# The last two tiles of layer two's expert retrieval: 256 row gathers replaced by a dense sweep over all 16384 experts

## The chip, the cores and the metric

One NeuronCore of one Trainium2 chip runs the whole program. The metric is the device time of one launch in microseconds (us). All arithmetic is in f32.

## The reference, cut to what matters

The reference runs two layers over 640 tokens of width 1024 (512 prompt tokens, then 8 streams of 16 tokens). In each layer, after the token mixer, comes the retrieval of single-neuron experts ("peer"):

```python
v1, i1 = lax.top_k(s1, 16); v2, i2 = lax.top_k(s2, 16)     # 128 keys in each half, 8 heads
cand = (v1[..., :, None] + v2[..., None, :]).reshape(T, 8, 256)
sv, si = lax.top_k(cand, 16)
e = i1[si // 16] * 128 + i2[si % 16]                       # one of 16384 experts
g = jax.nn.softmax(sv, axis=-1)                            # 8 x 16 = 128 picks per token
act = jax.nn.gelu(jnp.einsum('td,tkd->tk', hx, u[ex])) * gx
out = jnp.einsum('tk,tkd->td', act, v[ex])
```

Then `x = x + g2 * out`, and after layer two a final RMSNorm closes the trunk. u and v are 16384 x 1024 in each layer. As each pick stands for one of all 16384 experts, the same output comes from a sum over all experts with a gate matrix that is zero where an expert wasn't picked.

## The kernel before

The 640 tokens are five tiles of 128 in each layer, so ten expert tiles, numbered 0 to 9 (5 to 9 are layer two). A tile has 128 units. One unit is one pick for each of 128 tokens and head slots: GpSimd issues one indirect DMA (L672) that brings 128 rows of 8 KB (u and v side by side, 1 MB together) into one of eight ring buffers. Units are handled in pairs, 64 to a tile. For a pair VectorE takes two dot products of 1024 elements with the token rows (`dots`, L2010); ScalarE takes the gelu (L1466), multiplies by the gates (L1470) and writes a small diagonal matrix for each unit (L1476); TensorE multiplies the v halves by it, four column groups at a time (`values`, L1098); and that frees the ring buffer (semaphore `used`) for the gather eight units on. After each quarter (or eighth) of a tile the sums are turned back and added to the state xT (L1484, L1112, L2024 to L2033), and new token rows are turned by TensorE (L1120) and copied (L1495).

The picks of a tile come from VectorE: `sum_up` (L1894 to L1874) finds the best 16 of 256 sums, `look_up` (L1905 to L1917) translates them to keys, `put` (L1926, L1928) writes the expert numbers, and at places 25 to 27 the softmax follows. For tiles 8 and 9 these 29 places lie beside the pairs of tiles 7 and 8 (`choice_at`, `choice`).

The order of all this is one list, PLAN: each item is a pair, or none, and the mixing steps (r, i) laid beside it. Every engine walks the list in order and waits on semaphores, so a step that waits holds back everything that stands behind it on its engine. `window` spreads steps over pairs by the costs in `share`. Regions 0 to 3 are the mixing stages; region 4 + t is the final norm of tile t (`final`, eight steps: square L1427, sum L1053, root L1430, reciprocal L1975, scaling L1980, transposes L1062, copies L1436, store L1440). In the list's last part stand the pairs 12 to 63 of tile 7 with nothing beside them, tile 8 with the finals of tiles 5, 6 and 7 beside it, tile 9 with the final of tile 8, nine closing items, and the final of tile 9 by itself.

Weights of the mixing stages come from the SP queue through four slots (`load`). A tile of weights is used by `project` (L685): eight matmuls that accumulate over 8 x 128 rows.

Of the kernel before, what the change touches and what calls it, by code (L numbers as in the profile page):

```python
# [34 lines left out]
SLOTS = 4  # L35
TILES_E = DEPTH * NT

# [77 lines left out]

def share(r, i):
    if r >= REGIONS:
# [26 lines left out]
def plan():  # L144
# [22 lines left out]
    def pairs_of(*tiles):  # L167
        return [(s, p) for s in tiles for p in range(PAIRS)]
# [15 lines left out]
    window(free[-2:] + pairs_of(last)[:12], steps_of(3)[half[3]:], 0, 12)  # L184
    window(pairs_of(*range(last, 9))[12:16 + PAIRS * (8 - last)], [], 0, 1)
    window(pairs_of(8)[16:], [(REGIONS + t, i) for t in range(3) for i in range(FINAL)], 0, 44)
    window(pairs_of(9), [(REGIONS + 3, i) for i in range(FINAL)], 9, 60)
    for p in range(9):
        out.append(((TILES_E, p), []))
    for i in range(FINAL):  # L190
        out.append((None, [(REGIONS + 4, i)]))
    return out
# [20 lines left out]
def loads_in(r, i):  # L213
# [16 lines left out]
       "mod_main": 1, "mod_row": 1, "mod_sum": 1, "mod_add": 1}  # L230
CONSTS = 14
WRITTEN = DEPTH * 192
# [7 lines left out]
def within(s):  # L240

    return sum(1 for u in range(s + 1) if same_group(u))


def choice_at(t):


    return PAIRS * (t - 1) + {1: 30, 3: 14, 4: -20, 6: 30, 8: 16, 9: 16}.get(t, 8)

# [55 lines left out]
def build(nc, a):  # L305
    ctx = ExitStack()
    with ctx:
        def sb(name, shape, dt=F32):
            return ctx.enter_context(nc.sbuf_tensor(name, shape, dt))

        def sem(name):
            return ctx.enter_context(nc.semaphore(name))
# [56 lines left out]
        stream_of = sb("stream_of", [P, STREAMS])  # L369
        iota16 = sb("iota16", [P, TOPK])  # L370
        wdt = sb("wdt", [P, KT * HEADS])
        histT = sb("histT", [P, 18, 24])
# [130 lines left out]
        mod_slab = ring[:].rearrange("p n c -> p (n c)").rearrange("p (s c) -> p s c", s=4)  # L503
        fin_sq, fin_rs, fin_y = room(0, KT, P), room(1024, P), room(2048, D)

        with nc.Block() as block:
            @block.sync
            def _(sp):
# [115 lines left out]
                for _ in ahead:  # L624
                    pass

            @block.gpsimd
            def _(pool):
# [10 lines left out]
                put(pool.memset(cT[:], 0.0))  # L639
                put(pool.iota(iota16[:], [[1, TOPK]], base=0, channel_multiplier=0, allow_small_or_imprecise_dtypes=True))  # L640
                pool.wait_ge(consts, n)
                put(pool.affine_select(out=ident[:], in_=ident[:], compare_op=ALU.is_equal, fill=0.0, base=0,
# [34 lines left out]
            def _(pe):  # L677
# [366 lines left out]

                def final(t, i):
                    if i == 1:
                        pe.wait_ge(F["sq"], t + 1)
                        if t:
                            pe.wait_ge(F["mean"], t)
                        else:  # L1050
                            pe.wait_ge(S["p0"], chosen(REGIONS))
                        for k in range(KT):
                            last = pe.matmul(bank(7)[:, 0:P], ones[:], fin_sq[:, k, :], start=k == 0, stop=k == KT - 1)  # L1053
                        last.then_inc(F["sum"], 1)
                    if i == 5:
                        pe.wait_ge(F["y"], t + 1)
                        if t:
                            pe.wait_ge(F["copied"], 2 * t)
                        else:
                            pe.wait_ge(S["q_taken"], REGIONS * PER["q_taken"])  # L1060
                        for k in range(KT):
                            last = pe.transpose(bank(3, 2)[:, k * P:(k + 1) * P], hT[:, k, t * P:(t + 1) * P], ident[:])  # L1062
                        last.then_inc(F["turned"], 1)

                def mix(r, i):
                    if r >= REGIONS:
                        return final(r - REGIONS, i)
# [91 lines left out]
            def _(act):  # L1159
# [262 lines left out]
                def final(t, i):  # L1422
                    if i == 0:
                        act.wait_ge(E["o_read"], BLOCKS * (NT + t + 1))
                        if t:
                            act.wait_ge(F["sum"], t)
                        act.activation(fin_sq, xT[:, :, t * P:(t + 1) * P], ACT.Square).then_inc(F["sq"], 1)  # L1427
                    if i == 3:
                        act.wait_ge(F["mean"], t + 1)
                        act.activation(fin_rs, fin_rs, ACT.Sqrt).then_inc(F["root"], 1)  # L1430
                    if i == 6:
                        act.wait_ge(F["turned"], t + 1)
                        if t:
                            act.wait_ge(written, WRITTEN + 16 * t)
                        for half in range(2):
                            act.activation(fin_y[:, half * 512:(half + 1) * 512], bank(3 + half), ACT.Copy).then_inc(F["copied"], 1)  # L1436
                    if i == 7:
                        act.wait_ge(F["copied"], 2 * t + 2)
                        dst = a["y_prompt"].rearrange("o (t p) d -> p (o t) d", p=P)[:, t, :] if t < 4 else a["y_sample"].rearrange("b t d -> (b t) d")
                        act.dma_start(dst, fin_y).then_inc(written, 16)  # L1440

                def mix(r, i):
                    if r >= REGIONS:
                        return final(r - REGIONS, i)
# [53 lines left out]
                def pair(s, p):  # L1498
# [9 lines left out]
                    if place == 26:  # L1508
                        act.wait_ge(E["exp_in"], within(t - 1))
                        v = gates_of(t)  # L1510
                        act.activation(v, v, ACT.Exp).then_inc(E["exp_out"], 1)

# [10 lines left out]
                for e, steps in PLAN:  # L1523
                    for r, i in steps[:1]:
                        mix(r, i)
                    if e:
                        pair(*e)
                    for r, i in steps[1:]:
                        mix(r, i)
# [6 lines left out]
            def _(dve):  # L1536
# [432 lines left out]
                def final(t, i):  # L1969
                    if i == 2:  # L1970
                        dve.wait_ge(F["sum"], t + 1)
                        dve.tensor_scalar(fin_rs, bank(7)[:, 0:P], 1.0 / D, EPS, ALU.mult, ALU.add).then_inc(F["mean"], 1)
                    if i == 3:
                        dve.wait_ge(F["root"], t + 1)
                        st(dve.reciprocal(fin_rs, fin_rs))  # L1975
                    if i == 4:
# [4 lines left out]
                        ins.then_inc(F["y"], 1)  # L1981

                def mix(r, i):
                    if r >= REGIONS:
                        return final(r - REGIONS, i)
# [49 lines left out]
                def pair(s, p):  # L2035
# [8 lines left out]
                    t, place = choice(s, p)  # L2044
                    if t and place < 24:
                        m, piece = divmod(place, 6)
                        if piece < 2:
                            sum_up(t, 2 * m + piece)
                        elif piece < 4:
                            look_up(piece - 2)  # L2050
                        elif piece == 4:
                            put(t, 2 * m)
                            st(dve.tensor_copy(gate_of(t, 2 * m), sums[:]))
                    if place == 25:
                        settle()
                        v = gates_of(t)
                        st(dve.tensor_copy(den8.unsqueeze(3), v[:, :, :, 0:1]))
                        settle()
                        dve.tensor_tensor(v, v, b16(den8, TOPK), ALU.subtract)\
                           .then_inc(E["exp_in"], 1)  # L2060
                    if place == 27:
                        dve.wait_ge(E["exp_out"], within(t - 1))
                        gates(gates_of(t), den8)
                        dve.sem_inc(E["ready"], 1)

# [31 lines left out]
def layout(x):  # L2097
# [39 lines left out]
    arrays["keys"] = np.stack([x["peer_k1"], x["peer_k2"]], axis=1).transpose(3, 0, 1, 2).reshape(P, -1)  # L2137
    arrays["peer_uv"] = np.concatenate([x["peer_u"], x["peer_v"]], axis=-1)
    return {name: np.ascontiguousarray(v, np.float32) for name, v in arrays.items()}

# [17 lines left out]
```

## Time and profile before

| | |
|---|---|
| runs | 4451.35, 4452.58, 4458.94 us; median 4452.58 |
| profiled execution, span from first to last instruction | 4455.0 us |
| TensorE busy | 3178.2 us (71%) |
| VectorE busy | 2827.2 us (63%) |
| ScalarE busy | 1500.9 us (34%) |
| GpSimd busy | 1451.6 us (33%) |
| mean granted TensorE clock | 0.810 of 2.4 GHz |
| HBM read | 1597.63 MB, of it 1342.26 MB by the gathers' queue |

The profiled execution has no time of its own beside the span; it is set against the runs as it stands. In the profile a busy time counts an engine's instructions without the time between them. One f32 matmul of the program appears as two MATMUL records and two LDWEIGHTS records. A row of a stretch ends with the granted clock, the share of the 16 DMA engines and what they moved.

### The profile page before, as it was taken

How to read it: one execution, taken by the hardware profiler on the slowest of the kernel's cores; microseconds unless marked ns; L12 is line 12 of the kernel's file. 1: busy time of each engine (PE TensorE's matmuls, PEld its weight loads, DVE VectorE, ACT ScalarE, POOL GpSimd, SP SyncE). 2: the span in 40 equal slices, each digit the busy share in tenths (PEclk: the TensorE clock that was granted, in tenths of full speed). 3: DMA queues.
4: the chain of work that ended last, by engine and by line, in shares of the span. 5: the costliest groups of instructions: out<-in, count | busy, mean ns of one | idle time of the engine just before them, and what ended most of it. 6: DMA issues, size and time to landing. Idle time of an engine off the chain costs nothing.

```text
span 4455.0 us, 62120 instructions
## 1 busy us (share of the span) xinstructions
PE 3178.2 (71%) x22716; PEld 1871.3 (42%) x22716; DVE 2827.2 (63%) x6601; ACT 1500.9 (34%) x4719; POOL 1451.6 (33%) x1298
## 2 busy tenths in 40 slices
PE   7899966878998544599988758879987444444443
PEld 3456844555544322244566535555544221121111
DVE  2422178875458977786754797785459885585554
ACT  2125124445222222354632335363232222232222
POOL 0000023322332354444433334223332443444342
PEclk9999978889998756699999878889998655565555
DMA  8343478899999899999999999989998999999997
GB/s 340 128 155 124 134 300 346 345 340 349 400 419 369 352 408 419 396 393 400 413 418 418 412 386 388 371 340 403 417 407 344 358 421 419 421 419 420 421 421 331
DMA packets 285245, 1610.96 MB, mean 362 GB/s; under 512 B 61786, under 2 KB 66704, under 8 KB 117900
## 3 DMA queue, kind: packets, MB, share of 16 engines
q0 software_dynamic: 184320, 1342.26, 73.7%
q1 hardware_dynamic: 80656, 256.81, 15.5%
q10 hardware_dynamic: 19964, 7.91, 0.7%
q8 instruction: 180, 2.95, 0.3%
q14 instruction: 125, 1.02, 0.1%
HBM read 1597.63 MB, written 7.91 MB: 360 GB/s over the span
## 4 chain that ended last, share of the span: by engine, by line
DMA 26%; PE 23%; DVE 20%; ACT 6%; issue 4%; POOL 2%; ACTq 0%; SPq 0%; DVEq 0%; POOLq 0%
DMA ring<-in_peer_uv,units 25%; PE psum L685 15%; DVE ring L2010 8%; PE psum L1098 5%; POOL ring L672 2%; DVE both L1868 1%; ACT diag L1476 1%; PE psum L1120 1%; DVE best L1874 1%; DVE best L1867 1%; DVE best L1871 1%; DVE places L1867 1%; DVE places L1874 1%; DVE best L1864 1%; DVE sums_of L1871 1%
## 5 line engine op out<-in xcount | busy, mean ns | idle before, releaser
L672 POOL DMA_INDIRECT ring<-in_peer_uv,units x1280 | 1448.4, 1132 | 2967.5 <-PE psum L1098 2157.3
L2010 DVE SCALAR_TENSOR_TENSOR ring<-ring,hrow 128x1024 f32<-128x1024 f32 x1280 | 1539.2, 1223 | 878.7 <-DMA ring<-in_peer_uv,units 822.6
L1098 PE MATMUL psum<-ring,diag 128*32 128x256 f32 x10240 | 918.2, 490 | 997.0 <-ACT diag L1476 996.9
L685 PE MATMUL psum<-hT,wslot 128*128 128x384 f32 (+1 forms) x4192 | 1238.8, 451 | 16.0 <-DVE region L1765 6.3
L685 PEld LDWEIGHTS psum<-hT,wslot 128*128 128x128 f32 x4192 | 810.8, 198 | 421.4 <-issue 91.0
L1098 PEld LDWEIGHTS psum<-ring,diag 128*32 128x32 f32 x10240 | 327.3, 131 | 1520.6 <-ACT diag L1476 1183.2
L1466 ACT ACTIVATE gel<-hid 128x2 f32<-128x2 f32 x640 | 129.1, 202 | 1765.2 <-DVE ring L2010 1751.6
L685 PE MATMUL psum<-region,wslot 128*128 128x256 f32 (+1 forms) x1536 | 441.5, 442 | 4.7 <-ACT region L1360 3.6
L685 PEld LDWEIGHTS psum<-region,wslot 128*128 128x128 f32 x1536 | 290.1, 193 | 140.4 <-issue 26.0
L1476 ACT ACTIVATE diag<-pick,wgt 128x32 f32<-128x32 f32 x1280 | 331.5, 306 | 0.0
L1470 ACT ACTIVATE wgt<-gel,units 128x1 f32<-128x1 f32 x1280 | 307.3, 287 | 20.9
L1120 PE MATMUL psum<-ident,hT 128*32 128x128 f32 x3584 | 171.9, 352 | 128.2 <-ACT hrow L1495 128.2
L1120 PEld LDWEIGHTS psum<-ident,hT 128*32 128x32 f32 x3584 | 140.5, 144 | 172.9 <-issue 138.7
L1623 DVE SCALAR_TENSOR_TENSOR region<-region,vec 128x384 f32<-128x384 f32 (+1 forms) x144 | 81.0, 562 | 159.9 <-ACT region L1232 157.2
L1373 ACT ACTIVATE region<-psum 128x256 f32<-128x256 f32 (+1 forms) x64 | 27.8, 434 | 309.5 <-PE psum L685 309.5
L2010 DVE DVE_READ_ACCUMULATOR ring<-ring,hrow 128x1 f32 x1280 | 105.1, 82 | 0.0
L1466 ACT ACT_TABLE_LOAD x64 | 82.1, 1283 | 1.1
L1763 DVE SCALAR_TENSOR_TENSOR region<-region,psum 128x384 f32<-128x384 f32 (+1 forms) x32 | 15.5, 485 | 98.4 <-ACT region L1317 98.4
L1839 DVE SCALAR_TENSOR_TENSOR region<-region,psum 128x256 f32<-128x256 f32 (+1 forms) x32 | 15.6, 486 | 95.3 <-PE psum L685 95.3
L1833 DVE SCALAR_TENSOR_TENSOR region<-region,psum 128x256 f32<-128x256 f32 (+1 forms) x32 | 15.6, 486 | 88.8 <-PE psum L685 52.5
L725 PE MATMUL psum<-ring,cT 128*32 128x512 f32 x384 | 47.9, 618 | 31.0 <-DMA ring<-in_w_modt 15.7
L1193 ACT ACTIVATE region<-psum 128x512 f32<-128x512 f32 x24 | 14.3, 597 | 154.0 <-PE psum L733 141.9
(258 smaller groups left out, 2807.7 us busy)
## 6 DMA issues: line engine op xcount, KB each, us to landing
wslot<-in_w_tiles SPq DMA_DIRECT2D x360, 512.0 KB
ring<-in_w_modt SPq DMA_DIRECT2D x24, 2048.0 KB, 8.6
ring<-in_peer_uv,units POOLq DMA_INDIRECT x1280, 13.7
wslot<-in_w_gate SPq DMA_DIRECT2D x32, 128.0 KB
region<-in_states_t SPq DMA_DIRECT2D x16, 256.0 KB, 12.5
region<-in_states_n SPq DMA_DIRECT2D x16, 256.0 KB, 11.6
out_new_ssd_sample<-region ACTq DMA_DIRECT2D x16, 256.0 KB, 19.6
xT<-in_x_t SPq DMA_DIRECT2D x1, 2560.0 KB, 8.9
```

What stands on the lines that cost most here:

```text
L672: pool.indirect_dma_start(ring[:, n, :], None, table, bass.IndirectOffsetOnAxis(ap=units[:, s % 2, block, 0, quad:quad + 1].bitcast(U32), ...
L685: last = pe.matmul(out, wslot[:, n % SLOTS, k * P:(k + 1) * P], src(k), start=k == 0, stop=k == KT - 1)
L1098: last = pe.matmul(psum[c * BLOCK:(c + 1) * BLOCK, block % 2, block // 2 * 256:(block // 2 + 1) * 256], diag[:, n, :], ring[:, n, D + c * ...
L1120: last = pe.matmul(out[c * BLOCK:(c + 1) * BLOCK, :], v, ident[:], start=True, stop=True)
L1466: act.activation(gel[:, v], hid[:, v], ACT.Gelu_apprx_tanh).then_inc(E["gelu"], 1)
L1470: act.activation(wgt[:, c:c + 1], gel[:, c:c + 1], ACT.Copy, scale=units[:, s % 2, block, 1, quad + u:quad + u + 1])\
L1476: act.activation(diag[:, pick % RING, :], pick32[:], ACT.Copy, scale=wgt[:, pick % 16:pick % 16 + 1])\
L1623: st(dve.scalar_tensor_tensor(y, x[:, k:k + NY], w(k), y, ALU.mult, ALU.add))
L1867: st(dve.max_index(places[:, i, 0:8], vals[:, i, 0:8], src[:, i, :]))
L1871: st(dve.max(vals[:, i, 8:16], work[:, i, :]))
L1874: st(dve.max_index(places[:, i, 8:16], vals[:, i, 8:16], work[:, i, :]))
L2010: dve.scalar_tensor_tensor(out=ring[:, n, 0:D], in0=ring[:, n, 0:D], scalar=1.0, in1=hrow[:, e % 2, :], op0=ALU.mult, op1=ALU.mult, accum_ ...
```

## The change

Tiles 8 and 9 (layer two's last 128 prompt tokens and the 128 stream tokens) no longer have gathers. In their place:

- The constants get a 128-wide iota. The list's last part is written anew: beside pairs 12 to 45 of tile 7 stand the finals of tiles 5 and 6, the picks of tiles 8 and 9 (58 places) and 64 build groups; beside pairs 46 to 63 and the nine closing items stand the first 60 steps of a dense sweep; the other 70 steps stand without pairs, with the final of tile 7 between them; then come one step that adds the results, and the finals of tiles 8 and 9 three places apart.
- A build group makes the gates of four tokens. VectorE compares key numbers with the iota (one instruction, 1024 elements to a partition); ScalarE multiplies one of the halves by the gates (four instructions, 128 x 128); TensorE multiplies the two one-hot matrices (four matmuls, 128 x 128 by 128 x 128: for each token a 128 x 128 matrix of gates over the experts); ScalarE copies 512 columns to a stage of 16 tokens, and SP stores each stage (1 MB) in HBM. There are two buffers of each.
- A dense step j handles 128 experts: eight matmuls (128 x 128 by 128 x 256 tokens) give the hidden values, ScalarE takes the gelu (128 x 256), VectorE multiplies by the gates (128 x 256), and two steps later eight more matmuls (the same shape) accumulate into four PSUM banks. SP loads 1 MB of experts for each step into six slots, four of them ahead, and 1 MB of gates for every eight steps in runs of 512 bytes.

In PLAN:

```diff
+    tail = pairs_of(last)[12:]
+    early = [(REGIONS + t, i) for t in range(2) for i in range(FINAL)]
+    choices = [(CH, i) for i in range(2 * CH_STEPS)]
+    builds = [(BU, i) for i in range(GROUPS)]
+    beside = 34
+    window(tail[:beside], early + choices + builds, 0, beside)
+    rest = tail[beside:] + [(TILES_E, p) for p in range(9)]
+    dense = [(DE, j) for j in range(KEYS + LAG)]
+    window(rest, dense[:60], 0, len(rest))
+    for n, step in enumerate(dense[60:]):
+        out.append((None, [step]))
+        if 10 <= n < 10 + 2 * FINAL and n % 2 == 0:
+            out.append((None, [(REGIONS + 2, (n - 10) // 2)]))
+    out.append((None, [(DE, KEYS + LAG)]))
```

SyncE, behind all weight loads:

```diff
+                for j in range(AHEAD):
+                    expert_tile(j)
+                for g in range(DTOK // STAGE):
+                    sp.wait_ge(*dense("read", (g + 1) * STAGE // GROUP))
+                    sp.dma_start(gate_rows[:, g, :], stage[g % 2].rearrange("p e t -> p (e t)")).then_inc(gates_out[g % 2], 16)
+                for n in range(2):
+                    sp.wait_ge(*stage_out(DTOK // STAGE - 2 + n))
+                for c in range(2):
+                    gate_chunk(c)
+                for j in range(AHEAD, KEYS):
+                    if j >= DSLOTS:
+                        sp.wait_ge(*dense("used", j - DSLOTS + 1))
+                    expert_tile(j)
...
```

TensorE:

```diff
+                def gate_group(i):
+                    pe.wait_ge(*dense("gated", i + 1))
+                    if i >= 2:
+                        pe.wait_ge(*dense("read", i - 1))
+                    for t in range(GROUP):
+                        last = pe.matmul(bank(5 + i % 2)[:, t * KEYS:(t + 1) * KEYS], hot[:, i % 2, 1, t, :], hot[:, i % 2, 0, t, :],
+                                         start=True, stop=True)
+                    last.then_inc(Dn["built"][0], 1)
...
+                def experts(j):
+                    if j < KEYS:
+                        pe.wait_ge(*slab(j))
+                        if j:
+                            pe.wait_ge(*dense("gelu", j))
...
+                        for k in range(KT):
+                            last = pe.matmul(bank(7)[:, 0:DTOK], dslot[:, j % DSLOTS, k * P:(k + 1) * P], hT[:, k, TT - DTOK:TT],
+                                             start=k == 0, stop=k == KT - 1)
+                        last.then_inc(Dn["hidden"][0], 1)
+                    if 0 <= j - LAG < KEYS:
+                        n = j - LAG
...
+                        pe.wait_ge(*dense("act", n + 1))
+                        for k in range(KT):
+                            last = pe.matmul(bank(3, 4)[:, k * DTOK:(k + 1) * DTOK], dslot[:, n % DSLOTS, D + k * P:D + (k + 1) * P],
+                                             hidden[:, n % 4, :], start=n == 0 and k % 2 == 0, stop=n == KEYS - 1, skip_group_check=True)
+                        last.then_inc(Dn["used"][0], 1)
```

ScalarE:

```diff
+                def gate_group(i):
+                    act.wait_ge(*dense("hot", i + 1))
+                    for t in range(GROUP):
+                        v = hot[:, i % 2, 0, t, :]
+                        ins = act.activation(v, v, ACT.Copy, scale=pickT[:, 2, i * GROUP + t:i * GROUP + t + 1])
+                    ins.then_inc(Dn["gated"][0], 1)
+                    if i:
+                        read_group(i - 1)
...
```

VectorE:

```diff
+                def gate_group(i):
...
+                    if i >= 2:
+                        dve.wait_ge(*dense("built", i - 1))
+                    shape = [P, 2, GROUP, KEYS]
+                    dve.tensor_tensor(hot[:, i % 2], iota128[:].unsqueeze(1).unsqueeze(1).to_broadcast(shape),
+                                      pickT[:, 0:2, i * GROUP:(i + 1) * GROUP].unsqueeze(3).to_broadcast(shape), ALU.is_equal).then_inc(Dn["hot"][0], 1)
...
+                def experts(j):
+                    if j < KEYS:
+                        c = j // CHUNK_E
+                        dve.wait_ge(*chunk_in(c))
+                        dve.wait_ge(*dense("gelu", j + 1))
+                        v = hidden[:, j % 4, :].rearrange("p (g t) -> p g t", t=STAGE)
+                        dve.tensor_tensor(v, v, gchunk[:, c % 2, :, j % CHUNK_E, :], ALU.mult).then_inc(Dn["act"][0], 1)
```

## Rows read from the trace of the kernel before

**Rows 1.** The page's 40 slices of the span: busy tenths, granted clock, DMA.
```profile
PE   7899966878998544599988758879987444444443
DVE  2422178875458977786754797785459885585554
PEclk9999978889998756699999878889998655565555
GB/s 340 128 155 124 134 300 346 345 340 349 400 419 369 352 408 419 396 393 400 413 418 418 412 386 388 371 340 403 417 407 344 358 421 419 421 419 420 421 421 331
```

**Rows 2.** Stretches: length, busy PE, PEld, DVE, ACT, POOL, clock, DMA, GB/s.
```profile
3531.00:4436.00 905.00, 393.77 (x3890) 168.15 (x3882) 543.20 (x1049) 240.35 (x968) 375.73 (x356) 0.56 1.01 417
...
3000.00:3250.00 250.00, 245.48 (x1465) 135.20 (x1454) 125.75 (x237) 78.38 (x260) 96.62 (x82) 0.99 1.01 410
```

**Rows 3.** Groups of VectorE by form, 3535 to 4455 us.
```profile
L2010 DVE SCALAR_TENSOR_TENSOR ring<-ring,hrow 128x1024 f32<-128x1024 f32 x357 | 435.0, 1225 | 355.2 <-DMA ring<-in_peer_uv,units 347.2 <-ACT hrow L1495 7.0
```

**Rows 4.** VectorE in order of time around pair 12 of tile 7.
```profile
3528.89 1.22 DVE L2010 SCALAR_TENSOR_TENSOR ring<-ring,hrow 128x1024 f32<-128x1024 f32 x1
...
3530.04 1.22 DVE L2010 SCALAR_TENSOR_TENSOR ring<-ring,hrow 128x1024 f32<-128x1024 f32 x1
```

**Rows 5.** TensorE in order of time, 2708 to 2723 us, L685 with 256 columns.
```profile
2708.51 7.17 PE L685 MATMUL psum<-hT,wslot 128*128 128x256 f32 x32
2715.62 1.07 PE L1098 MATMUL psum<-ring,diag 128*32 128x256 f32 x16
2716.62 3.72 PE L685 MATMUL psum<-hT,wslot 128*128 128x256 f32 x16
```

**Rows 6.** Line 685 alone, 2700 to 2750 us: PE, PEld, clock, DMA.
```profile
2700.00:2750.00 50.00, 36.40 (x160) 29.82 (x160) 1.00 1.00 404
```

**Rows 7.** VectorE in order of time: a sum_up and the two look_ups.
```profile
3558.19 0.18 DVE L1894 CAST keyf<-best 128x32 f32<-128x32 uint32 x1
3558.28 0.42 DVE L1895 TENSOR_TENSOR both<-best 128x256 f32<-128x256 f32 x1
...
3561.10 1.22 DVE L2010 SCALAR_TENSOR_TENSOR ring<-ring,hrow 128x1024 f32<-128x1024 f32 x1
...
3563.40 0.17 DVE L1905 TENSOR_SCALAR parts<-places 128x32 uint32<-128x32 uint32 x1
...
3563.92 0.69 DVE L1911 TENSOR_TENSOR both<-partf,iota 128x512 f32<-128x512 f32 x1
...
3566.09 1.23 DVE L2010 SCALAR_TENSOR_TENSOR ring<-ring,hrow 128x1024 f32<-128x1024 f32 x1
```

**Rows 8.** ScalarE in order of time, 3899 to 3902 us.
```profile
3899.30 0.52 ACT L1476 ACTIVATE diag<-pick,wgt 128x32 f32<-128x32 f32 x2
3899.83 1.28 ACT L1430 ACT_TABLE_LOAD   x1
3901.13 0.31 ACT L1430 ACTIVATE region<-region 128x128 f32<-128x128 f32 x1
```

**Rows 9.** Groups of ScalarE by form, 3531 to 4455 us.
```profile
L1495 ACT ACTIVATE hrow<-psum 128x512 f32<-128x512 f32 x28 | 16.1, 575 | 0.0
```

**Rows 10.** All engines in order of time: the last final norm.
```profile
4433.93 1.22 DVE L2010 SCALAR_TENSOR_TENSOR ring<-ring,hrow 128x1024 f32<-128x1024 f32 x1 [1.22 <-DMA ring<-in_peer_uv,units]
...
4440.32 1.06 ACT L1427 ACTIVATE region<-xT 128x1024 f32<-128x1024 f32 x1 [1.76 <-DVE xT L2033]
...
4441.43 3.50 PE L1053 MATMUL psum<-region,ones 128*128 128x128 f32 x16 [2.13 <-ACT region L1427]
...
4446.62 2.19 DVE L1980 SCALAR_TENSOR_TENSOR hT<-xT,vec,region 128x128 f32<-128x128 f32 x8
...
4448.87 1.97 PE L1062 MATMUL psum<-ident,hT 128*128 128x128 f32 x8 [3.94 <-DVE hT L1980]
...
4451.98 0.34 ACTq L1440 DMA_DIRECT2D out_y_sample<-region  x1
```

More of the change, by code:

```diff
@@ L35 @@
 SLOTS = 4
-TILES_E = DEPTH * NT
+TILES_E = DEPTH * NT - 2
+DENSE = (TILES_E, TILES_E + 1)
+DTOK = 2 * P
+DSLOTS = 6
+AHEAD = 4
+CH, BU, DE = 100, 101, 102
+CH_STEPS = 29
+GROUP = 4
+LAG = 2
+GROUPS = DTOK // GROUP
+STAGE = 16
+CHUNK_E = 8
 FIRST, COUNT = (0, 3), (3, 2)
@@ L184, in plan @@
     window(free[-2:] + pairs_of(last)[:12], steps_of(3)[half[3]:], 0, 12)
[L185 to L191, printed above, removed]
+    tail = pairs_of(last)[12:]
[12 more added lines that the diff above has]
+    out.append((None, [(DE, KEYS + LAG)]))
+    for i in range(FINAL + 3):
+        for t, lag in ((3, 0), (4, 3)):
+            if 0 <= i - lag < FINAL:
+                out.append((None, [(REGIONS + t, i - lag)]))
     return out
@@ L329, in build, with dense, slab, chunk_in @@
         F = {n: sem("final_" + n) for n in ("sq", "sum", "mean", "root", "y", "turned", "copied")}
-        stepped = sem("dve_step")
+        slab_in = mod_in + [sem(f"slab_in_{s}") for s in range(4, DSLOTS)]
+        Dn = {"turned": (S["qturn"], 1), "picks": (U["c"], 1), "hot": (U["ax"], 1), "gated": (U["exp"], 2), "built": (S["dt_turned"], REGIONS),
+              "read": (S["late"], PH), "hidden": (S["mod_main"], 24), "gelu": (S["mod_row"], 24), "act": (S["mod_add"], 24),
+              "used": (S["mod_sum"], 24), "chosen": (E["ready"], sum(passes(t) for t in range(TILES_E))), "added": (E["o_read"], BLOCKS * TILES_E)}
+        gates_in = [loaded["hist"], loaded["wdt"]]
+        gates_out = [state_out[0], state_out[1]]
+        stepped = sem("dve_step")
+        def dense(name, n):
+            return Dn[name][0], Dn[name][1] + n
+        def slab(j):
+            return slab_in[j % DSLOTS], 16 * (j // DSLOTS + 1) + (96 if j % DSLOTS < 4 else 0)
+        def chunk_in(c):
+            return gates_in[c % 2], 16 * (DEPTH + c // 2 + 1)
+        def stage_out(g):
+            return gates_out[g % 2], 16 * (state_stores(DEPTH - 1, (7, 3)[g % 2]) + g // 2 + 1)
         def at(name, n, i=0):
@@ L1045, in final @@
                 def final(t, i):
+                    low, turn = fin_bank(t)
                     if i == 1:
@@ L1052, in final @@
                         for k in range(KT):
-                            last = pe.matmul(bank(7)[:, 0:P], ones[:], fin_sq[:, k, :], start=k == 0, stop=k == KT - 1)
+                            last = pe.matmul(bank(low)[:, 0:P], ones[:], fin_sq(t)[:, k, :], start=k == 0, stop=k == KT - 1)
                         last.then_inc(F["sum"], 1)
@@ L1061, in final, with choices @@
                         for k in range(KT):
-                            last = pe.transpose(bank(3, 2)[:, k * P:(k + 1) * P], hT[:, k, t * P:(t + 1) * P], ident[:])
+                            last = pe.transpose(bank(turn, 2)[:, k * P:(k + 1) * P], hT[:, k, t * P:(t + 1) * P], ident[:])
                         last.then_inc(F["turned"], 1)
+                def choices(i):
+                    n, place = divmod(i, CH_STEPS)
+                    if place == CH_STEPS - 1:
+                        pe.wait_ge(*dense("chosen", n + 1))
+                        if n:
+                            pe.wait_ge(*dense("picks", n))
+                        else:
+                            pe.wait_ge(F["mean"], 2)
+                        for w in range(3):
+                            last = pe.transpose(bank(7)[:, w * P:(w + 1) * P], flat[:, n, w, :], ident[:])
+                        last.then_inc(Dn["turned"][0], 1)
@@ L1065, in mix @@
                 def mix(r, i):
+                    if r >= CH:
+                        return {CH: choices, BU: gate_group, DE: experts}[r](i)
                     if r >= REGIONS:
@@ L1423, in final @@
                     if i == 0:
[L1424 to L1427, printed above, removed]
+                        if t < 3:
+                            act.wait_ge(E["o_read"], BLOCKS * (NT + t + 1))
+                        else:
+                            act.wait_ge(*dense("added", t - 2))
+                        act.activation(fin_sq(t), xT[:, :, t * P:(t + 1) * P], ACT.Square).then_inc(F["sq"], 1)
                     if i == 3:
@@ new lines, in read_group @@
+                def read_group(i):
+                    act.wait_ge(*dense("built", i + 1))
+                    g, q = divmod(i, STAGE // GROUP)
+                    if g >= 2 and q == 0:
+                        act.wait_ge(*stage_out(g - 2))
+                    act.activation(stage[g % 2][:, :, q * GROUP:(q + 1) * GROUP].rearrange("p e t -> p t e"),
+                                   bank(5 + i % 2).rearrange("p (t e) -> p t e", t=GROUP), ACT.Copy).then_inc(Dn["read"][0], 1)
+                def experts(j):
+                    if j < KEYS:
+                        act.wait_ge(*dense("hidden", j + 1))
+                        if j == 0:
+                            act.wait_ge(*dense("chosen", len(DENSE)))
+                        if j >= 4:
+                            act.wait_ge(*dense("used", j - 3))
+                        act.activation(hidden[:, j % 4, :], bank(7)[:, 0:DTOK], ACT.Gelu_apprx_tanh).then_inc(Dn["gelu"][0], 1)
@@ L1523, in _ @@
                 for e, steps in PLAN:
-                    for r, i in steps[:1]:
+                    first = sum(r < CH for r, _ in steps[:1])
+                    for r, i in steps[:first]:
                         mix(r, i)
@@ L1527, in _ @@
                         pair(*e)
-                    for r, i in steps[1:]:
+                    for r, i in steps[first:]:
                         mix(r, i)
@@ L1981, in final, with put_keys @@
                         ins.then_inc(F["y"], 1)
+                def put_keys(t, j):
+                    if j == 0:
+                        for h in range(passes(t - 2)):
+                            for block in range(1 if h else BLOCKS):
+                                dve.wait_ge(spread_of[t % 2][h][block], 16 * spreads(t - 2, h))
+                    for q in range(2):
+                        d = flat[:, t - DENSE[0], q, :].rearrange("p (r c) -> p r c", r=BLOCKS)
+                        st(dve.tensor_copy(d[:, j % BLOCKS:j % BLOCKS + 2, j // BLOCKS * TOPK:(j // BLOCKS + 1) * TOPK],
+                                           partf[:, q, :].rearrange("p (h k) -> p h k", h=2)))
@@ L2044, in pair @@
                     t, place = choice(s, p)
[L2045 to L2064, printed above, removed]
+                    if t:
+                        choose(t, place)
                 dve.wait_ge(loaded["vec"], 16)
```

121 lines of the change are left out of this document (113 added, 8 removed).

## The prediction

> **What bounds the kernel now.** I read the page's slices first, then the stretches, then VectorE's and TensorE's instructions in order of time. From slice 32 on the DMA moves some 420 GB/s while TensorE is busy four or five tenths at a clock near 0.55 [rows 1]. From 3531 to 4436 us the DMA engines are full (share 1.01, 417 GB/s), VectorE is busy 543 of 905 us, TensorE 394 [rows 2]; VectorE's idle time before the dot products, 355 us, ends nearly always with a gather's landing (347 us) [rows 3]. So this last part is bound by the gathers' bytes. The 357 dots that are left at 3535 us put the first of the last 360, pair 12 of tile 7, at 3528.89 us, and the last starts at 4433.93 [rows 3, 4, 10]: 905 us for 360 units, 2.51 us for one, which is 1.05 MB at 417 GB/s. In the middle of layer two, by contrast, TensorE is the bound: 245 of 250 us busy at clock 0.99 from 3000 to 3250 us [rows 2].
>
> Nothing ahead of pair 12 of tile 7 is changed but one iota in the setup and, in the queue of SP, work behind the last load. So the clock of this prediction starts at 3529 us, and 926 us of the profiled 4455.0 lie behind it. What the change must beat is these 926 us.
>
> **What goes.** 256 units at 2.51 us: 642 us of DMA time, and with it the turning of tiles 8 and 9. The picks and finals stay, but where they lay beside a DMA-bound stream at no cost, they now lie beside 34 pairs.
>
> **Dense sweep, the largest term.** A step has sixteen matmuls of 128 x 128 by 128 x 256, and 128 steps have 2048. The same shape stands at L685: 32 records, which are sixteen matmuls, start at 2708.51, and the next work starts at 2715.62 us, at clock 1.00: 7.11 us, 0.444 us each [rows 5, 6]. So 128 x 7.11 = 910 us of TensorE, whatever the other engines do. Is anything else the bound? DMA: 128 MB of experts and 16 MB of gates at 417 GB/s are some 360 us. ScalarE's gelu (128 x 256) and VectorE's product (128 x 256, 0.42 us by L1895 [rows 7]) are under 1 us of 7.1. The wait of the next hidden matmuls on the gelu (they share one bank) is covered by the eight matmuls of two steps ago, 3.55 us. If ScalarE is then still held by a pair's diagonals, which wait for two dots (2.30 us [rows 4]), it comes to product 0.4, dots 2.3, diagonals some 1.3, gelu 0.4: 4.4 us after the hidden matmuls before, where TensorE has 3.55 + 3.55 us and the pair's own values: no stall. Clock: with TensorE busy without a break it was granted 0.99 to 1.00 for 250 us [rows 2]; the sweep is as dense, so I take 1.00.
>
> Beside it on TensorE: the values of 36 units at 0.50 us (two units in 1.00 us between 2715.62 and 2716.62 [rows 5]), 18 us; turning rows and sums of what is left of tile 7, 4 us; the final of tile 7, half of 3.50 + 1.97 us (that row was at the low clock [rows 10]), 3 us. Sum 935 us. At the start the last stage has to be stored, and the first chunk of gates read back, before step 2 can use them: two transfers of 1 MB with their latency, some 18 us against 10.7 us of hidden matmuls; I take 8 us of wait (bounds 0 and 18).
>
> **Ahead of it: the 34 pairs.** Were they still bound by gathers they would take 68 x 2.51 = 171 us. VectorE has more than that:
> - Finals of tiles 5 and 6: all eight steps stand beside little more than one pair each, in order on every engine, so the chain is exposed: from 4440.32 to 4451.98 us, 11.7 us [rows 10]. Two, with the dots of two or three pairs between: 29 us for 2.5 pairs.
> - Picks: a sum_up is 2.91 us (3558.19 to 3561.10), a first look_up 2.69 (3563.40 to 3566.09), a second 2.17 (three instructions of 0.69 and their gaps) [rows 7]. For a tile 8 x 2.91 + 4 x (2.69 + 2.17) + 4 = 47 us, for two 94 us. 17.5 pairs of dots at 2.30 us: 40 us. Two softmaxes wait for ScalarE with a table load of 1.28 us each way [rows 8], and two turnings of the picks go VectorE, TensorE, ScalarE and back: 16 us. Two residuals: 2 us. Sum 152 us.
> - Builds: 64 groups beside 14 pairs. The comparison of 1024 elements: 0.42 at 256, 0.69 at 512 [rows 7], so 1.24 us at 1024. ScalarE: four products of 128 x 128; two of 128 x 32 take 0.52 and one of 128 x 128 takes 0.31 [rows 8]: 1.3 us; the copy of 512 columns 0.575 [rows 9]; with semaphores 2.0 us. TensorE: four matmuls with 128 columns, eight of which took 3.50 us at the low clock [rows 10]: 1.75 us, or 0.9 at full clock. With two buffers a group needs half of 1.24 + 1.3 + 1.75 + 0.25, 2.27 us, at the low clock, and 2.0 (ScalarE) at the full one: I take 2.15. A pair between groups puts its two dots in the way, 2.6 us with the waits. (64 x 2.15) + (14 x 2.6) = 174 us.
>
> Together 355 us. Lower bound: VectorE without a wait, 7 of finals, 94, 64 x 1.24 = 79, 34 x 2.30 = 78: 258 us. Upper: finals 40, picks 165, groups of 3.2 us and 4 us for a pair, 261: 466 us. I take 355, since each engine's row is sure and only the meshing is not. The gathers are off the path here: 171 us of bytes, with 16 MB of stores and 4 MB of experts added, 220 us.
>
> **End.** VectorE adds the results (eight instructions of 0.27, then 1024 elements twice, 5 us), and two finals follow, three places apart. They share the root's buffer and the output's buffer, so the second runs some 4 us behind the first: 22 us, where today 21 lie between the last dot's start and the end [rows 10].
>
> **Sum.** 3529 + 355 + 935 + 8 + 22 = 4849 us, 394 over the profiled 4455.0 and 8.8% over it. The median of the runs is 2.4 below the span, less than they differ among themselves, so I add nothing.
>
> The Trainium skill ("TensorE: Matmul & The Clock Gate", Back-to-back issue gap) gives a sustained spacing of about 81 ns at 128 columns and 131 at 512 for one pass; between these, 256 columns in four passes would be an estimated 0.39 us. By that the sweep would be 800 us and the sum 4739. The row of this very shape says 0.444 [rows 5], and the row decides.
>
> **Rivals.**
> 1. *The 34 pairs mesh perfectly.* VectorE is never kept waiting: 258 in place of 355 us, 4752. For it: VectorE already starts behind, dots back to back at 3528.89 [rows 4]. Against: two buffers and four engines in a ring.
> 2. *The builds are a ring, not a pipeline.* At the low clock, with stage stores that wait behind gathers (a stage's buffer comes free one stage later), a group costs 3.2 us and a pair 4: 87 us more, 4936.
> 3. *The sweep doesn't keep TensorE full.* A wait of 0.9 us in each of 128 steps (gelu or product late, clock low in between) adds 115 us: 4964. Against: the cover computed above.
> 4. *Columns don't set the spacing but weight loads do.* Those of L685 were busy 29.82 us for 80 matmuls, 0.373 each [rows 6]; 2048 x 0.071 = 145 us less: 4704. Against: that is also the floor only if the 256 columns hide behind it, and the spacing shown is 0.444.
> 5. *Not slower.* One mechanism: in a long run of equal matmuls f32 costs far less than at L685. The point from which it decides: 926 - 355 - 30 - 25 = 516 us for the sweep, 0.25 us a matmul; even with the 34 pairs at the gathers' pace (171 us) it is 700 us, 0.34 us, below the weight loads' own 0.373. At 0.34 and 171 us it would be 4455. Nothing in the rows speaks for it.
>
> **Chances.** Forecast 0.45, rival 1 0.20, rival 2 0.17, rival 3 0.12, rival 4 0.04, rival 5 0.02. The range 4735 to 4990 holds the forecast and rivals 1 to 3 with their spread, and leaves out rivals 4 and 5 and sums of two that add up. Under 0.2% a measurement can't tell a change from none. Only rival 5 is not slower: faster 0.01, same 0.01, slower 0.98.
>
> **What would show it.** In the profile after: the last dot before the first dense step near 3529 + 355 us; the groups' comparison x64 at 1.24 us; 2048 dense matmuls (4096 records) with TensorE over 95% busy at clock 1.00 for some 930 us; DMA near 190 GB/s there; sixteen matmuls in 7.1 us. It would be wrong in the main if a step took clearly less than 7 us, or if the stretch ahead of the sweep were near 171 us, as the gathers would set it.

## The result and the profile after

The changed kernel takes 4782.88 us (median of 4 runs, 4775.99 to 4789.47) against 4452.41 us (4 runs): ratio 1.0738, 95% interval 1.0723 to 1.0753. It is 330 us slower; 4849 had been forecast, with 4735 to 4990 as the range. The profiled execution is the lowest of the four, with a span of 4774.1 us.

The page's slices of the changed kernel (to set against [rows 1]):

```profile
PE   7899947879975446899876687998733699999998
...
DVE  2432478774479876866459887546988721100001
...
PEclk9999968889987667999997888999865999999999
...
GB/s 335 143 121 138 125 386 328 364 348 399 418 377 346 414 419 383 399 413 417 418 419 385 389 375 346 397 416 410 353 354 252 305 318 277 186 170 168 178 171 97
```

The end of the program has changed hands. In the last ten slices the DMA's 420 GB/s are gone; in the last eight TensorE is at eight or nine tenths with a granted clock of 9 tenths or more, and VectorE is at two tenths or less. The stretches say where the time is (columns as in [rows 2]); they are, row by row, the sweep beside pairs, the sweep alone, then the builds, the picks, and the finals of tiles 5 and 6 that lie ahead of it:

```profile
3835.94:4083.00 247.06, 244.99 (x1350) 204.08 (x1347) 49.81 (x97) 31.17 (x113) 26.20 (x28) 1.00 0.80 290
4083.00:4749.80 666.80, 666.80 (x3134) 584.74 (x3132) 49.01 (x115) 43.82 (x112) 0.00 (x0) 1.00 0.47 162
3681.65:3835.94 154.29, 104.54 (x866) 81.65 (x866) 108.84 (x124) 148.56 (x399) 37.55 (x30) 0.89 0.83 303
3542.00:3681.65 139.65, 43.55 (x470) 19.12 (x462) 127.82 (x341) 31.68 (x107) 37.43 (x37) 0.55 0.76 290
3517.67:3542.00 24.33, 14.16 (x124) 9.99 (x120) 13.71 (x33) 10.89 (x25) 7.55 (x7) 0.71 1.01 410
```

TensorE is busy 912 of the sweep's 914 us (3835.94 to 4749.80). In the picks it is VectorE, 128 of 140 us, in the builds ScalarE, 149 of 154 us. In none of them after the finals is the DMA full.

TensorE in order of time, once with a pair beside the sweep and once without:

```profile
4001.44 3.62 PE L1203 MATMUL psum<-best,region 128*128 128x256 f32 x16
4004.89 3.62 PE L1193 MATMUL psum<-hT,region 128*128 128x256 f32 x16
4008.34 3.62 PE L1203 MATMUL psum<-best,region 128*128 128x256 f32 x16
4011.89 1.07 PE L1242 MATMUL psum<-ring,diag 128*32 128x256 f32 x16
4012.89 3.72 PE L1193 MATMUL psum<-hT,region 128*128 128x256 f32 x16
4016.45 3.62 PE L1203 MATMUL psum<-best,region 128*128 128x256 f32 x16
```

From one group of eight matmuls to the next it is 3.45 us (4004.89 to 4008.34), 0.432 us a matmul; the group ahead of the values, whose matmuls have weights of 32 columns, takes 3.55 (4008.34 to 4011.89), and the one after them 3.56. The values themselves are the 1.00 us of [rows 5].

### The profile page after: what moved, and what is told of

It reads as the page before. It is cut to its first block, busy times and chain, and to the rows that moved or that the text cites. A ratio compares the mean times of both kernels' runs of the same rounds, so it can differ in the third digit from the quotient of the medians.

```text
span 4774.1 us, 65636 instructions
## 1 busy us (share of the span) xinstructions
PE 3857.8 (81%) x24754; PEld 2605.7 (55%) x24754; DVE 2639.2 (55%) x6273; ACT 1527.9 (32%) x4503; POOL 1186.7 (25%) x1043
## 4 chain that ended last, share of the span: by engine, by line
PE 40%; DVE 19%; DMA 11%; ACT 9%; issue 3%; POOL 1%; ACTq 0%; DVEq 0%; SPq 0%; POOLq 0%
PE psum L780 14%; DMA ring<-in_peer_uv,units 10%; PE psum L1203 9%; PE psum L1193 9%; DVE ring L2285 7%; PE psum L1242 4%; ACT wslot L1604 1%; DVE both L2063 1%; POOL ring L767 1%; ACT diag L1672 1%; ACT region L1617 1%; PE psum L1264 1%; DVE both L2110 1%; DVE partf L2112 1%; DVE both L2106 1%
## 5 line engine op out<-in xcount | busy, mean ns | idle before, releaser
L767 POOL DMA_INDIRECT ring<-in_peer_uv,units x1024 | 1183.3, 1156 | 2879.6 <-PE psum L1242 2108.5
L2285 DVE SCALAR_TENSOR_TENSOR ring<-ring,hrow 128x1024 f32<-128x1024 f32 x1024 | 1223.3, 1222 | 501.9 <-DMA ring<-in_peer_uv,units 452.9
L1242 PE MATMUL psum<-ring,diag 128*32 128x256 f32 x8192 | 666.4, 452 | 594.2 <-ACT diag L1672 594.1
L1242 PEld LDWEIGHTS psum<-ring,diag 128*32 128x32 f32 x8192 | 246.8, 122 | 953.4 <-ACT diag L1672 685.4
L1193 PE MATMUL psum<-hT,region 128*128 128x256 f32 x2048 | 464.8, 380 | 1.4 <-ACT best L1628 1.4
L1203 PE MATMUL psum<-best,region 128*128 128x256 f32 x2048 | 462.7, 379 | 0.1
L1193 PEld LDWEIGHTS psum<-hT,region 128*128 128x128 f32 x2048 | 387.2, 190 | 60.2 <-issue 8.5
L1203 PEld LDWEIGHTS psum<-best,region 128*128 128x128 f32 x2048 | 389.0, 190 | 53.3 <-issue 0.4
L1672 ACT ACTIVATE diag<-pick,wgt 128x32 f32<-128x32 f32 x1024 | 265.4, 306 | 0.0
L1180 PE MATMUL psum<-wslot 128*128 128x128 f32 x512 | 83.9, 315 | 48.7 <-ACT wslot L1604 48.7
```

The lines of the kernel that those rows point to most:

```text
L767: pool.indirect_dma_start(ring[:, n, :], None, table, bass.IndirectOffsetOnAxis(ap=units[:, s % 2, block, 0, quad:quad + 1].bitcast(U32), ...
L1180: last = pe.matmul(bank(5 + i % 2)[:, t * KEYS:(t + 1) * KEYS], hot[:, i % 2, 1, t, :], hot[:, i % 2, 0, t, :], start=True, stop=True)
L1193: last = pe.matmul(bank(7)[:, 0:DTOK], dslot[:, j % DSLOTS, k * P:(k + 1) * P], hT[:, k, TT - DTOK:TT], start=k == 0, stop=k == KT - 1)
L1203: last = pe.matmul(bank(3, 4)[:, k * DTOK:(k + 1) * DTOK], dslot[:, n % DSLOTS, D + k * P:D + (k + 1) * P], hidden[:, n % 4, :], start=n = ...
L1242: last = pe.matmul(psum[c * BLOCK:(c + 1) * BLOCK, block % 2, block // 2 * 256:(block // 2 + 1) * 256], diag[:, n, :], ring[:, n, D + c * ...
L1672: act.activation(diag[:, pick % RING, :], pick32[:], ACT.Copy, scale=wgt[:, pick % 16:pick % 16 + 1])\
```

## The experiments

The changed kernel's own two medians are 4782.88 and, on another chip (e8), 4778.79; e5, e6 and e7 ran on the chip of e8, e9 and e10 together on another.

**e1: the sweep in 16 bits.** The operands of the sweep are rounded from f32 to 16-bit floats on the chip, so this is no longer the f32 arithmetic of the other kernels. The edit in part:

```diff
+                                dve.tensor_copy(e16[:, m % N16, 0:D], dslot[:, m % DSLOTS, 0:D]).then_inc(in16["u"], 1)
...
+                        act.activation(e16[:, j % N16, D:2 * D], dslot[:, j % DSLOTS, D:2 * D], ACT.Copy).then_inc(in16["v"], 1)
...
-                            last = pe.matmul(bank(7)[:, 0:DTOK], dslot[:, j % DSLOTS, k * P:(k + 1) * P], hT[:, k, TT - DTOK:TT],
+                            last = pe.matmul(bank(7)[:, 0:DTOK], e16[:, j % N16, k * P:(k + 1) * P], h16[k // 4][:, k % 4, :],
```

To find room there are four slots of loads in place of six, and the first step waits for the last stage.

> The dense sweep's operands are rounded to 16-bit floats on the chip: VectorE copies each tile's u half, ScalarE its v half, the gated hidden values are written in 16 bits; the same 2048 matmuls of 256 columns then need one pass in place of four. Loads, gates, pairs and everything ahead stay. Theory (TensorE's columns alone set the sweep): a step falls from 6.91 us to what the loads allow, 1.18 MB at 417 GB/s, 2.8 us, so the last 68 steps fall from 470 to about 192 us and the 60 beside pairs from 435 to about 260; 4783 - 450 = about 4330, faster than the kernel before. Rival (the sweep is held by its own chain hidden, gelu, product, or by the expert loads): the step stays above 5 us, 4600 or more.

Measured: 4338.89 us (4 runs; about 4330 expected), 0.975 of the kernel before (0.972 to 0.978). Its sweep runs from 3853.4 to 4312 us, 459 in place of 914. It starts 21 us after the last comparison, where the changed kernel has 7: here VectorE rounds the tokens and the first tiles only once the first gates are back. The stretches of e1's sweep, its two halves:

```profile
3853.00:4083.00 230.00, 145.72 (x1192) 99.04 (x1193) 95.98 (x180) 89.79 (x197) 33.37 (x28) 0.82 1.00 390
4083.00:4312.00 229.00, 161.30 (x1239) 125.40 (x1238) 81.93 (x161) 104.55 (x156) 0.00 (x0) 0.91 0.99 373
```

And from its waits in the same stretch, who waited for whom (us in total, times, longest):

```profile
DVE region L2262 <- DMA region<-in_peer_tiles: 249.4, 108, 13.2
```

The DMA engines are full in both halves, VectorE waits for expert tiles and TensorE for VectorE. Where tiles had landed, TensorE looks like this:

```profile
4167.70 0.60 PE L1201 MATMUL psum<-both,region 128*128 128x256 f16 x4
4168.14 0.60 PE L1201 MATMUL psum<-stT,region 128*128 128x256 f16 x4
4168.58 1.04 PE L1212 MATMUL psum<-best,region 128*128 128x256 f16 x8
```

An f16 matmul is one record, and eight of them take 0.88 us (4167.70 to 4168.58), 0.109 each: a quarter of the 0.432 of f32. That is what "four passes" and "one pass" stand for here. So TensorE's f32 matmuls had set the sweep, and the loads are the next bound, as the theory said. The rival is out: the step stays far below 5 us. The second half's 1239 matmuls are some 76 steps in 229 us, 3.0 us each, and its DMA share is 0.99.

**e2: 128 columns in place of 256.**

```diff
-                            last = pe.matmul(bank(7)[:, 0:DTOK], dslot[:, j % DSLOTS, k * P:(k + 1) * P], hT[:, k, TT - DTOK:TT],
+                            last = pe.matmul(bank(7)[:, 0:P], dslot[:, j % DSLOTS, k * P:(k + 1) * P], hT[:, k, TT - DTOK:TT - P],
```

and likewise for the second eight. Tile 9's tokens are left out of the sweep by this, so its results are not those of the reference.

> All 2048 f32 matmuls of the sweep stream 128 columns in place of 256; the same weights are loaded. Tile 9's half of the tokens is left out of the sweep. Theory: columns set the spacing at 256 (0.432 us), and the two weight loads of 0.187 us are the next floor, so the spacing falls only to about 0.375 us, 117 us less: 4666. Rival: weight loads hide wholly behind whatever streams, the spacing halves to about 0.22 us, 430 us less: 4350. Second rival: weight loads set the spacing already, nothing changes: 4783.

Measured: 4392.19 us, ratio 0.9854 (0.9831 to 0.9877), 390 us less than the changed kernel: my theory (4666) missed, and the first rival (4350) is right. Its TensorE and its weight loads in order of time:

```profile
4249.79 1.95 PE L1193 MATMUL psum<-hT,region 128*128 128x128 f32 x16
4251.58 1.95 PE L1203 MATMUL psum<-best,region 128*128 128x128 f32 x16
4253.36 1.95 PE L1193 MATMUL psum<-hT,region 128*128 128x128 f32 x16
```

```profile
4251.47 1.87 PEld L1203 LDWEIGHTS psum<-best,region 128*128 128x128 f32 x16
4253.25 1.87 PEld L1193 LDWEIGHTS psum<-hT,region 128*128 128x128 f32 x16
```

Eight matmuls start every 1.79 us, 0.223 each, almost exactly half of 0.432. The sixteen weight loads fit in the same 1.87 us, though each is recorded with some 0.19 us: their records overlap, so the sum of their durations was no floor. Of the 428 us that 2048 x 0.209 would give back, 390 came: TensorE waited 17 us for expert tiles and 10 for the first product, and in this execution the sweep began at 3845.3 us, 9 later.

**e3: the pairs ahead of the sweep.** In PLAN:

```diff
-    window(rest, dense[:60], 0, len(rest))
-    for n, step in enumerate(dense[60:]):
+    window(rest, [], 0, len(rest))
+    for n, step in enumerate(dense, -60):
```

> One part of the change undone: the last 18 pairs of tile 7 and the nine closing items stand ahead of the sweep, not beside its first 60 steps. Theory: they then cost their gathers, 36 x 2.51 = 90 us and some 10 for the closing, and take off TensorE's path in the sweep the 25 us of their values and turnings: 75 us more, 4858. Rival (they share the sweep's bound, so laying them beside gains nothing): within 20 us of 4783.

Measured: 4844.85 us, 62 more than the changed kernel (expected 75). From the last comparison to the first dense matmul it is 98.4 us where the changed kernel has 7.4, and from the first to the last group of L1193 it is 878.8 in place of 903.2. The two e3 stretches:

```profile
3833.00:3931.00 98.00, 39.61 (x421) 17.56 (x420) 46.71 (x77) 27.44 (x107) 34.30 (x30) 0.61 0.98 391
3931.00:4813.00 882.00, 880.84 (x4086) 774.98 (x4087) 58.57 (x140) 54.00 (x134) 0.00 (x0) 1.00 0.48 163
```

91 more and 24 less: the overlap that the change makes is worth what it looks like, the gathers' time less TensorE's part of the pairs. It is just far smaller than the sweep.

**e4: the finals of tiles 5 and 6 beside the sweep.**

```diff
-        if 10 <= n < 10 + 2 * FINAL and n % 2 == 0:
-            out.append((None, [(REGIONS + 2, (n - 10) // 2)]))
+        if 4 <= n < 4 + 2 * 3 * FINAL and n % 2 == 0:
+            out.append((None, [(REGIONS + (n - 4) // 2 // FINAL, (n - 4) // 2 % FINAL)]))
```

and they are dropped from the list ahead of the picks.

> The finals of tiles 5 and 6 no longer stand ahead of the picks but, like that of tile 7, between steps of the sweep that have no pairs. Theory: their exposed chains ahead of the picks, 24 us less the dots of two pairs that stay, go (20 us less), and TensorE gets 2 x 2.8 us more in the sweep: 4783 - 15 = 4768. Rival: the ScalarE table loads for the root now hold back the gelu and so TensorE in each of the sixteen places: 4783 or more.

Measured: 4764.98 us (4759.19 to 4769.99), 18 less (expected 15). The two kernels ran on different chips, but their ratios to the kernel before lie apart too (1.0678 to 1.072 against 1.0723 to 1.0753). The groups of L1193 span 908.6 us, 5.4 more than in the changed kernel: the two finals' own matmuls, and no wait for table loads.

**e5: the gates on VectorE.**

```diff
-                    dve.tensor_tensor(hot[:, i % 2], iota128[:].unsqueeze(1).unsqueeze(1).to_broadcast(shape),
...
+                    for t in range(GROUP):
+                        u = i * GROUP + t
+                        ins = dve.tensor_scalar(hot[:, i % 2, 0, t, :], iota128[:], pickT[:, 0, u:u + 1], pickT[:, 2, u:u + 1], ALU.is_equal, ALU.mult)
```

> ScalarE's four products in each build group are left to VectorE: the comparison covers only one half (512 elements), and four instructions of 128 elements compare and multiply by the gate at once. The results are the same. Theory: the builds are paced by ScalarE, 1.98 us for a group (products 1.14, copy 0.84), 154 us beside 14 pairs; VectorE would need 0.65 + 4 x 0.18 = 1.4 us, 8.6 us with a pair's dots, 120 us: 34 less, 4749. Rival (VectorE's share of the ring is what paces it, and it grows): no gain or a loss, 4783 or more.

Measured: 4766.72 us against e8's 4778.79 on the same chip: 12 less where 34 were expected. The ranges of the runs touch (4760.18 to 4772.16 and 4771.31 to 4790.52), so the profiles have to carry this. VectorE of e5 in order of time:

```profile
3719.37 0.69 DVE L2227 TENSOR_TENSOR wslot<-iota,wslot 128x512 f32<-128x512 f32 x1
3719.98 1.11 DVE L2231 TENSOR_SCALAR wslot<-iota,wslot 128x128 f32<-128x128 f32 x4
3721.01 0.68 DVE L2227 TENSOR_TENSOR wslot<-iota,wslot 128x512 f32<-128x512 f32 x1
```

A group is 1.64 us on VectorE (0.26 us for each small instruction, not 0.18), 9.8 us with a pair's dots; from the first comparison to the first dense matmul it is 144.5 us, against 155.0 in e8. VectorE is busy 135 of the 150 us from 3680 to 3830: one engine's bound has only been exchanged for the next one's.

**e6: the stage written in one run.**

```diff
-                    act.activation(stage[g % 2][:, :, q * GROUP:(q + 1) * GROUP].rearrange("p e t -> p t e"),
+                    act.activation(stage[g % 2][:].rearrange("p e t -> p (e t)")[:, q * 512:(q + 1) * 512],
```

> ScalarE's copy of 512 gate columns to the stage is written in one run in place of steps of 64 bytes; the gates then lie in the wrong order, so the tokens of tiles 8 and 9 get wrong sums. Theory: the strided write is why the copy takes 1.04 us and not the 0.575 of the row of before; with 0.58 a group needs 1.6 us on ScalarE, or 1.75 by the ring of two buffers, 15 to 25 us less: 4763. Rival (the copy's length comes from PSUM or the instruction's size, not the stride): 4783, copy still 1.04.

The gates then lie in the wrong order, so the results of tiles 8 and 9 are wrong.

Measured: 4780.36 us, the same as e8 (4763 expected). ScalarE's groups in e6 (columns as in [rows 9]), and below them the changed kernel's:

```profile
L1604 ACT ACTIVATE wslot<-wslot 128x128 f32<-128x128 f32 x256 | 81.3, 389 | 10.8 <-DVE wslot L2232 10.8
...
L1617 ACT ACTIVATE region<-psum 128x512 f32<-128x512 f32 x64 | 36.9, 576 | 3.3 <-PE psum L1180 2.3 <-DMA gate_rows<-region 1.0
```

```profile
L1604 ACT ACTIVATE wslot<-wslot 128x128 f32<-128x128 f32 x256 | 80.1, 387 | 1.8 <-DVE wslot L2232 1.8
...
L1617 ACT ACTIVATE region<-psum 128x512 f32<-128x512 f32 x64 | 66.6, 1041 | 2.1 <-PE psum L1180 2.1
```

The stride was the cause of the long copy (0.576 without, 1.041 with), but 30 us less of ScalarE bought 4 us (151.2 in place of 155.0 from the first comparison to the sweep) and none in the medians. The reason is in VectorE's rows of e6:

```profile
3713.97 1.22 DVE L2232 TENSOR_TENSOR wslot<-iota,wslot 128x1024 f32<-128x1024 f32 x1 [1.42 <-PE psum L1180]
3715.62 1.23 DVE L2232 TENSOR_TENSOR wslot<-iota,wslot 128x1024 f32<-128x1024 f32 x1 [0.42 <-PE psum L1180]
3717.76 1.23 DVE L2232 TENSOR_TENSOR wslot<-iota,wslot 128x1024 f32<-128x1024 f32 x1 [0.91 <-PE psum L1180]
```

Between pairs, comparisons follow each other by 1.65 and 2.14 us in turn, because each waits for TensorE to have used its buffer. The ring of comparison, products and matmuls over two buffers needs 1.9 us a group, the mean of the two, and ScalarE had needed 1.98. Two bounds lay 0.1 us apart.

**e7: all together**, e1 with e4 and e5.

> The 16-bit sweep, the gates on VectorE and the finals beside the sweep in one kernel. Theory: e1's 4339, less 34 for the builds and 18 for the finals: 4287, which is 3.7% under the kernel before. Rival (the sweep is now bound by the expert loads, and SyncE may load only four tiles ahead, so work ahead of it that goes isn't given back in full; and the finals now stand in steps of 3 us, where they cover less): 4310 to 4340.

Measured: 4313.73 us, ratio 0.9695 (0.9677 to 0.9712); again as e10, 4313.48 us, 0.9691 (0.9675 to 0.9707). 25 us under e1 where the sum of the parts gave 52 by their expectations and 30 by what they had measured. So the theory's 4287 missed, and the rival's 4310 to 4340 came: the sweep, held by loads, takes 464 us in place of 459.

**e8: the changed kernel again**, the base of e5 to e7.

> The changed kernel as it is, on the chip of e5 to e7, so that their few per cent are compared side by side: 4783 within 10 us. If it moves by more, differences under that size between calls say nothing.

Measured: 4778.79 us (4771.31 to 4790.52), ratio 1.0733 (1.0707 to 1.076).

**e9 and e10: the gates in 16 bits, and e7 again.**

```diff
-CHUNK_E = 8
+CHUNK_E = 16
...
-        gate_rows = nc.dram_tensor("gate_rows", [P, DTOK // STAGE, KEYS * STAGE], F32)
+        gate_rows = nc.dram_tensor("gate_rows", [P, DTOK // STAGE, KEYS * STAGE], F16)
```

> e7 with the gate matrix stored and read back in 16 bits: 8.4 MB each way in place of 16.8 MB, read in 8 chunks of sixteen steps, still in runs of 512 bytes. Theory (with a one-pass sweep the loads bound it: DMA share 0.99 over e1's whole sweep): 8.4 MB less to read at e1's 373 GB/s are 22 us, the sweep falls from 465 to about 443 us, 4313 - 22 = 4291. Rival (ScalarE's gelu and copy, 1.43 us a step, VectorE or the short lead of four tiles bind): 4313 within 6.

> e7 again, on the chip of e9, to compare the two side by side: 4313 within 8 us.

Measured: e9 4304.49 us, ratio 0.9672 (0.965 to 0.9695), 9 under e10 where 22 were expected (4291); the ranges of runs still touch (4298.25 to 4315.47 and 4307.88 to 4318.22). The sweep did give more than that: 3844.3 to 4277.4 us, 433, against 462 in e10. But it began 22 us later. ScalarE's copies ahead of it, e9 and then e10:

```profile
L1624 ACT ACTIVATE region<-psum 128x512 f16<-128x512 f32 x64 | 144.5, 2566 | 2.2 <-PE psum L1188 1.9
```

```profile
L1624 ACT ACTIVATE region<-psum 128x512 f32<-128x512 f32 x64 | 66.9, 1050 | 36.0 <-PE psum L1188 33.7 <-DMA gate_rows<-region 2.2
```

The strided copy with a 16-bit output takes 2.57 us, and ScalarE has no idle time left in the builds. What the loads gave back, the copy took.

## Why the prediction was right, and where its sizes were off

Against the profiled span of 4774.1 us the forecast is 75 us too high: 11 in what lies ahead of the change, 37 in the 34 pairs, 29 in the sweep, 2 the other way at the end. These add up rather than cancel, so the hit isn't one of errors that happened to meet.

**The dense sweep: right in mechanism, too large in the size of one matmul.** TensorE without a break at clock 1.00, and the DMA at 197 GB/s over the whole sweep where near 190 had been expected: as forecast. The term of 910 us used 0.444 us for a matmul, from sixteen at L685. The rows above show why that was too much: the sixteen of L685 stood alone between smaller matmuls, with values (L1098, weights of 32 columns) behind them, and each change between the two kinds of matmul takes 0.1 us. Within the sweep a step is 6.91 us, so 128 steps are 884, and the changes at the 18 pairs come to nearly 4. With 18 us of values, 6 of turnings and final and some 3 of waits that is the 914 seen, to within a us. The wait at the start was 8 us in the sum; TensorE really lost some 2: VectorE was held 16.0 us by the first gates' chunk, hidden behind three groups of hidden matmuls, as the step had it, and for the rest better than I allowed.

**Finals ahead of the picks:** 24.4 us for 29. The chain was exposed as said.

**Picks:** 139.6 us for 152. The instructions are those of [rows 7]. The sum had 16 us for the waits of the softmaxes and the turnings of the picks; VectorE's waits in this stretch are 6.4 us in all, 6.2 of them for the two softmaxes.

**Builds:** 154.3 us for 174. The group had 2.15 us and the pair 2.6; measured are 1.98 and 1.97. ScalarE's 2.0 us was right as a sum and wrong in its parts (products 1.14, not 1.3; copy 1.04 recorded, not 0.575, since the write's stride doubled it). The clock was 0.89 there and not low, and so TensorE's part of the ring was short. e5 and e6 show that ScalarE and the ring were both at the limit.

**End:** 24.3 us for 22 (4749.8 to 4774.1). **What lies ahead:** pair 12 of tile 7 came at 3517.7 us in this execution and at 3525.1 in e8, against the 3528.89 of before [rows 4]; of the dots, this kernel had done two units more than the kernel before by 1000 us, having been level at 800. That this part differs by some ten us between executions of the same instructions is seen, but its cause was not looked for.

**The rivals.** Rival 1 (VectorE never waits, 258 us) named the right direction, but went too far: the stretch took 318 us, between it and the 355 of the forecast. Rival 2 (a ring at 3.2 us) didn't come; there was a ring, at 1.9 us. Rival 3 didn't come: the gelu's cover held. Rival 4 (weight loads as the floor) was wrong in its premise, by e2: at half the columns the spacing halved to 0.223, below the 0.373 that it took for a floor. The Trainium skill's sustained spacing ("TensorE: Matmul & The Clock Gate", Back-to-back issue gap), from which I had worked out an estimated 0.39 us for this shape, isn't borne out either: the sweep shows 0.432. Rival 5 asked for 0.25 us a matmul; with 256 columns only the 16-bit sweep of e1 gets under that, and then the loads decide.

**Why the change loses.** It trades 642 us of gathers for 914 us of TensorE, 272 more. The 34 pairs ahead, which by their gathers would take 171 us, take 318 with the finals, picks and builds beside them, 147 more. The 36 units beside the sweep no longer cost their own 90 us of gathers (net of what they put on TensorE, which is in the 914, e3 has this overlap at 62). With 3 more at the end the sum is 332 us; the profiled spans lie only 319 apart, because the changed kernel was 11 us ahead when this part began. The bytes that it saves do pay once a matmul of the sweep doesn't take four passes: e1 differs from it by the sweep's arithmetic and the room and rounding for it alone, and is faster than the kernel before.

## What to carry to other kernels

When gathers are to be traded for dense work, price the dense side first by the spacing of a matmul of the very shape and type, from rows without a change of tiling among them: in f32 it was four passes, and that alone decided (4783 us in f32, 4339 with operands rounded to 16 bits). Work that was free beside a DMA-bound stream has its full price when the stream goes away, so count it anew. And before shortening an engine's part of a ring of buffers, compute the ring: here 30 us less on ScalarE was worth 4.

## What the runs showed of the hardware that I had not expected

- Recorded weight loads overlap. In f32, 128 x 128, they are recorded with 0.19 us each, yet sixteen of them fit in 1.87 us (e2). Weight loads busy 88% of the sweep (584.74 of 666.80 us) were no sign that they bound it.
- Each change between full-width matmuls and matmuls of 32 columns cost 0.1 us (3.45 us for a group of eight among its like, 3.55 ahead of such a change, 3.56 behind it), and the sixteen of L685, which stood between two changes, took 7.11 against 6.91 in the sweep.
- ScalarE's copy of 512 columns from PSUM takes 0.576 us into one run (e6), 1.04 with f32 written at steps of 64 bytes, and 2.57 with 16-bit values written at steps of 32 bytes (e9). A 16-bit output in one run isn't slow: 1024 columns from SBUF take 1.05 (e10).
